# Shared expert with channels as rows, added to h at once, with the routing steps between its products

## The edit

The shared expert is now made with channels as partitions: gate and up are each two halves of 128 hidden channels over all 512 tokens, and down is eight tiles of 128 channels over 512 tokens. VectorE adds each of these, times its g2 column, to `K.h` at once, so that no shared rows are copied, turned or stored. TensorE's order becomes: gate half 0, counting, first half of up half 0, sorting, its second half, places, gate half 1, lists 0 and 1, up half 1, lists 2 and 3, down. Both `total_rows` and `other_rows` are cleared at the start by GpSimd, the gathers into the buffers that lie over `K.u` wait for the last up product, and one scratch row buffer of the four in `X.y` is carved on its own.

```diff
--- before.py
+++ after.py
@@ -1116,16 +1116,14 @@
         self.sel = [K.carve(NT, P) for _ in range(2)]
         self.rhs = [K.carve(NT, 6) for _ in range(2)]
         self.info = [K.carve(8) for _ in range(self.TURN)]
-        self.shared_y = [K.u[:, 2 * t:2 * t + 2, :].rearrange("p a b -> p (a b)") for t in range(NT)]
-        self.x_rows = [K.carve(D) for _ in range(NT)] + self.shared_y
+        self.x_rows = [K.carve(D) for _ in range(NT)] + \
+            [K.u[:, 2 * t:2 * t + 2, :].rearrange("p a b -> p (a b)") for t in range(NT)]
         self.xT = [K.carve(KD, P) for _ in range(2)]
         self.chosenT, self.scoreT = (self.xT[n].rearrange("p a b -> p (a b)")[0:E_ALL, 0:T] for n in range(2))
         self.act, self.hid = [K.carve(F_E) for _ in range(2)], [K.carve(F_E) for _ in range(2)]
         self.hidT = [K.carve(2, P) for _ in range(2)]
-        last = K.carve(D)
-        self.act += [last[:, n * F_E:n * F_E + F_E] for n in (0, 1)]
-        self.hid += [last[:, n * F_E:n * F_E + F_E] for n in (2, 3)]
-        self.y = [K.carve(D) for _ in range(2)] + [last, K.sq_both[:, :]]
+        self.y = [K.carve(D) for _ in range(3)] + [K.sq_both[:, :]]
+        self.shared_act, self.shared_hid = (self.y[n].rearrange("p (j t) -> p j t", t=T) for n in (1, 2))
         self.ring = [K.carve(2048) for _ in range(6)] + [slot[:, :] for slot in K.W.slots]
 
     def part(self, r, n, rows, cols):
@@ -1393,6 +1391,59 @@
 
 
 
+def shared_gate_pe(K, q, w0, j):
+    pe, w = K.nc.tensor, K.W.tile(w0 + 1, KD, F_E)
+    pe.wait_ge(*K.W.here(w0 + 1))
+    K.bank(2 * j, q.act, "shared gate", j)
+    products(pe, K.psum[:, 2 * j, :], column_terms(w, j, K.u)) \
+        .then_inc(*(q.pe.tick("shared gate", 0) if j == 0 else K.W.left(w0 + 1, q.pe)))
+
+
+def shared_up_pe(K, q, w0, j, ks):
+    pe, w = K.nc.tensor, K.W.tile(w0 + 2, KD, F_E)
+    if ks[0] == 0:
+        pe.wait_ge(*K.W.here(w0 + 2))
+        K.bank(2 * j + 1, q.dve, "shared hid", j)
+    for k in ks:
+        ins = pe.matmul(K.psum[:, 2 * j + 1, :], w[:, k, j * P:(j + 1) * P], K.u[:, k, :], start=k == 0, stop=k == KD - 1)
+    if ks[-1] == KD - 1:
+        ins.then_inc(*(q.pe.tick("shared up", 0) if j == 0 else K.W.left(w0 + 2, q.pe)))
+
+
+def shared_down_pe(K, X, q, w0):
+    pe, w = K.nc.tensor, K.W.tile(w0 + 3, 2, D)
+    pe.wait_ge(*K.W.here(w0 + 3))
+    for j in range(2):
+        pe.wait_ge(*q.dve.at("shared hid", j))
+    for k in range(KD):
+        K.bank(k % 4, q.dve, "shared h", k)
+        products(pe, K.psum[:, k % 4, :], column_terms(w, k, X.shared_hid, 2)) \
+            .then_inc(*(q.pe.tick("shared y", k) if k < KD - 1 else K.W.left(w0 + 3, q.pe)))
+
+
+def shared_act(K, X, q, w0, j):
+    act = K.nc.scalar
+    act.wait_ge(*(q.pe.at("shared gate", 0) if j == 0 else q.pe.at("w", w0 + 1)))
+    act.activation(X.shared_act[:, j, :], K.psum[:, 2 * j, :], ACT.Silu).then_inc(*q.act.tick("shared gate", j))
+
+
+def shared_hid_dve(K, X, q, w0, j):
+    dve = K.nc.vector
+    dve.wait_ge(*q.act.at("shared gate", j))
+    dve.wait_ge(*(q.pe.at("shared up", 0) if j == 0 else q.pe.at("w", w0 + 2)))
+    dve.tensor_tensor(X.shared_hid[:, j, :], K.psum[:, 2 * j + 1, :], X.shared_act[:, j, :], ALU.mult) \
+        .then_inc(*q.dve.tick("shared hid", j))
+
+
+def shared_h_dve(K, q, w0, k):
+    dve = K.nc.vector
+    dve.wait_ge(*(q.pe.at("shared y", k) if k < KD - 1 else q.pe.at("w", w0 + 3)))
+    dve.scalar_tensor_tensor(K.h[:, k, :], K.psum[:, k % 4, :], K.mod[:, 40 + k:41 + k], K.h[:, k, :], ALU.mult, ALU.add) \
+        .then_inc(*q.dve.tick("shared h", k))
+
+
+
+
 def select_dve(K, X, q, b):
 
     dve, n, parts = K.nc.vector, b % 2, BLOCKS[b]
@@ -1435,13 +1486,13 @@
                 .then_inc(*(q.dve.tick("add lists", b) if i == len(parts) - 1 else q.dve.tick()))
 
 
-def gather_pool(K, X, q, b):
+def gather_pool(K, X, q, b, w0):
 
     pool = K.nc.gpsimd
     if b < NT:
         pool.wait_ge(*K.u_stored.at(NT - 1))
     elif b < X.AHEAD:
-        pool.wait_ge(*K.shared_stored.at(NT - 1))
+        pool.wait_ge(*q.pe.at("w", w0 + 2))
     else:
         pool.wait_ge(*q.pe.at("turn", b - X.AHEAD, 1))
     pool.wait_ge(*q.dve.at("gather list", b))
@@ -1576,7 +1627,7 @@
     if e:
         pool.wait_ge(*K.added.at(e - 1))
     else:
-        pool.wait_ge(*K.shared_stored.at(NT - 1))
+        pool.wait_ge(*K.cleared.at("all_in"))
     n = 1
     if len(parts) > 1:
         pool.wait_ge(*q.dve.at("add lists", e))
@@ -1596,37 +1647,21 @@
 
 
 def moe_pe(K, X, q, qu, w0):
-    pe = K.nc.tensor
-    wg, wu, wd = K.W.tile(w0 + 1, KD, F_E), K.W.tile(w0 + 2, KD, F_E), K.W.tile(w0 + 3, 2, D)
     router_pe(K, X, q, qu, w0)
     rows_pe(K, X, q)
-    pe.wait_ge(*K.W.here(w0 + 1))
-    pe.wait_ge(*K.W.here(w0 + 2))
-    for t in range(NT):
-        K.bank(t, q.dve, "shared hid", t)
-        products(pe, K.psum[:, t, 0:F_E], [(tile(K.u[:, k, :], t), wg[:, k, :]) for k in range(KD)]) \
-            .then_inc(*(q.pe.tick() if t < NT - 1 else K.W.left(w0 + 1, q.pe)))
-        products(pe, K.psum[:, t, F_E:2 * F_E], [(tile(K.u[:, k, :], t), wu[:, k, :]) for k in range(KD)]) \
-            .then_inc(*(q.pe.tick("shared up", t) if t < NT - 1 else K.W.left(w0 + 2, q.pe)))
+    shared_gate_pe(K, q, w0, 0)
     count_pe(K, X, q)
-    pe.wait_ge(*K.W.here(w0 + 3))
-    for t in range(NT):
-        pe.wait_ge(*q.dve.at("shared hid", t))
-        K.bank(7, q.dve, "shared hidT", t)
-        transposes(K, [(tile(K.psum[:, 7, :], j), X.hid[t][:, j * P:(j + 1) * P]) for j in range(2)]) \
-            .then_inc(*q.pe.tick("shared hidT", t))
-        if t == 1:
-            sort_pe(K, X, q)
-        if t == 3:
-            places_pe(K, X, q)
-        pe.wait_ge(*q.dve.at("shared hidT", t))
-        for half in range(2):
-            b = 2 * (t % 2) + half
-            K.bank(b, q.act, "shared y", t, half)
-            products(pe, K.psum[:, b, :], [(X.hidT[t % 2][:, j, :], wd[:, j, half * 512:half * 512 + 512]) for j in range(2)]) \
-                .then_inc(*(q.pe.tick("shared y", t, half) if (t, half) != (NT - 1, 1) else K.W.left(w0 + 3, q.pe)))
-    for b in range(4):
-        list_pe(K, X, q, b)
+    shared_up_pe(K, q, w0, 0, range(0, 4))
+    sort_pe(K, X, q)
+    shared_up_pe(K, q, w0, 0, range(4, 8))
+    places_pe(K, X, q)
+    shared_gate_pe(K, q, w0, 1)
+    list_pe(K, X, q, 0)
+    list_pe(K, X, q, 1)
+    shared_up_pe(K, q, w0, 1, range(0, 8))
+    list_pe(K, X, q, 2)
+    list_pe(K, X, q, 3)
+    shared_down_pe(K, X, q, w0)
     turn_pe(K, X, q, 0)
     gate_up_pe(K, X, q, 0)
     turn_pe(K, X, q, 1)
@@ -1641,22 +1676,12 @@
             list_pe(K, X, q, ahead)
 
 
-def shared_event(q, name, t, w):
-    return q.pe.at(name, t) if t < NT - 1 else q.pe.at("w", w)
-
-
 def moe_act(K, A, X, q, before, w0):
     act = K.nc.scalar
     router_act(K, A, X, q, before, w0)
-    for t in range(NT):
-        act.wait_ge(*shared_event(q, "shared up", t, w0 + 2))
-        act.activation(X.act[t], K.psum[:, t, 0:F_E], ACT.Silu).then_inc(*q.act.tick("shared gate", t))
+    shared_act(K, X, q, w0, 0)
     count_act(K, X, q)
-    for t in range(NT):
-        for half in range(2):
-            act.wait_ge(*(q.pe.at("shared y", t, half) if (t, half) != (NT - 1, 1) else q.pe.at("w", w0 + 3)))
-            act.activation(X.shared_y[t][:, half * 512:half * 512 + 512], K.psum[:, 2 * (t % 2) + half, :], ACT.Copy) \
-                .then_inc(*q.act.tick("shared y", t, half))
+    shared_act(K, X, q, w0, 1)
     turn_act(K, X, q, 0)
     gate_act(K, X, q, 0)
     turn_act(K, X, q, 1)
@@ -1672,24 +1697,20 @@
     dve = K.nc.vector
     router_dve(K, X, q, before)
     rank_dve(K, X, q)
-    for t in range(NT):
-        dve.wait_ge(*q.act.at("shared gate", t))
-        dve.tensor_tensor(X.hid[t], K.psum[:, t, F_E:2 * F_E], X.act[t], ALU.mult).then_inc(*q.dve.tick("shared hid", t))
-    for t in range(NT):
-        if t >= 2:
-            dve.wait_ge(*(q.pe.at("shared y", t - 2, 1)))
-        dve.wait_ge(*q.pe.at("shared hidT", t))
-        dve.tensor_copy(X.hidT[t % 2].rearrange("p a b -> p (a b)"), K.psum[:, 7, 0:F_E]) \
-            .then_inc(*q.dve.tick("shared hidT", t))
-        if t == 1:
-            sort_dve(K, X, q)
+    sort_dve(K, X, q)
+    shared_hid_dve(K, X, q, w0, 0)
     places_dve(K, X, q)
-    for b in range(2):
-        select_dve(K, X, q, b)
-    for b in range(4):
-        list_dve(K, X, q, b)
-        if b + 2 < 4:
-            select_dve(K, X, q, b + 2)
+    select_dve(K, X, q, 0)
+    select_dve(K, X, q, 1)
+    list_dve(K, X, q, 0)
+    select_dve(K, X, q, 2)
+    list_dve(K, X, q, 1)
+    select_dve(K, X, q, 3)
+    shared_hid_dve(K, X, q, w0, 1)
+    list_dve(K, X, q, 2)
+    list_dve(K, X, q, 3)
+    for k in range(KD):
+        shared_h_dve(K, q, w0, k)
     extra_places_dve(K, X, q)
     hid_dve(K, X, q, 0)
     for b in range(NB):
@@ -1705,24 +1726,20 @@
             list_dve(K, X, q, ahead)
 
 
-def moe_pool(K, X, q, before):
+def moe_pool(K, X, q, before, w0):
```

(19 more changed lines are left out.)

## The program it belongs to

```python
def moe_ffn(u, w_router, router_bias, we_gate, we_up, we_down, ws_gate, ws_up, ws_down):
    Bsz, S, D = u.shape
    N = Bsz * S
    uf = u.reshape(N, D)
    scores = jax.nn.sigmoid((uf @ w_router).astype(jnp.float32))
    choice = scores + router_bias.astype(jnp.float32)
    ...
    _, top_e = lax.top_k(masked, TOP_K)
    wts = jnp.take_along_axis(scores, top_e, axis=1)
    wts = wts / jnp.sum(wts, axis=-1, keepdims=True) * ROUTED_SCALE
    ...
    def expert_block(args):
        toks, ws, e = args
        xb = u_pad[toks]
        hid = jax.nn.silu(xb @ we_gate[e]) * (xb @ we_up[e])
        return (hid @ we_down[e]) * ws[:, None]
    ...
    shared = (jax.nn.silu(uf @ ws_gate) * (uf @ ws_up)) @ ws_down
    return (routed + shared).reshape(Bsz, S, D)

# in first_block, after the mixing branches:
        u2 = modulate(rmsnorm(h, norm_ffn_g[l]), sh2, sc2)
        h = h + g2[:, None, :] * moe_ffn(u2, ...)
```

## Baseline

| what | value |
|---|---|
| median of 3 runs | 2849.17 us (2845.86 to 2850.69) |
| the profiled execution, its own time | 2855.84 us |
| its span in the trace | 2854.5 us |
| mean granted TensorE clock | 0.975 |
| TensorE (PE) busy | 2666.0 us, 93% |
| VectorE (DVE) busy | 1038.5 us, 36% |
| ScalarE (ACT) busy | 704.4 us, 25% |
| GpSimd (POOL) busy | 166.2 us, 6% |
| chain that ended last, by engine | PE 11%, DVE 4%, ACT 2% |
| queue of the loads (q1) | 368.47 MB, 32.9% of 16 engines' span |

### One profiled run, no edit

One profiled execution on the slowest core, in us unless ns is written; L12 is line 12 of the kernel. 1 busy time (PEld: TensorE's weight loads), 2 busy tenths in 40 slices (PEclk: granted clock), 3 DMA queues, 4 the chain that ended last, 5 costly groups with the idle time before them and its releaser, 6 DMA issues. The chain is left out here.

```text
span 2854.5 us, 41743 instructions
## 1 busy us (share of the span) xinstructions
PE 2666.0 (93%) x17096; PEld 1560.1 (55%) x17096; DVE 1038.5 (36%) x2273; ACT 704.4 (25%) x1148; POOL 166.2 (6%) x128
## 2 busy tenths in 40 slices
PE   8999999999999899998989699999999989999897
PEld 3666665344446566565756434457885435455443
DVE  4566565322212322121221251037773123434412
ACT  2333332100002111111111111245552222333421
POOL 0000000000000122222222100000000000000000
PEclk9999999999999899999999899999998999999999
DMA  6221211233331889999998613411102121111100
GB/s 258 111 96 74 89 52 48 107 133 133 137 131 60 348 310 384 342 393 396 336 397 326 249 63 125 157 62 44 48 30 98 62 82 60 41 48 60 52 30 30
DMA packets 81997, 428.12 MB, mean 150 GB/s; under 512 B 16240, under 2 KB 16752, under 8 KB 39184
## 3 DMA queue, kind: packets, MB, share of 16 engines
q1 hardware_dynamic: 53872, 368.47, 32.9%
q0 software_dynamic: 18096, 37.80, 5.2%
q10 hardware_dynamic: 9840, 19.17, 1.8%
HBM read 394.88 MB, written 58.79 MB: 159 GB/s over the span
## 5 line engine op out<-in xcount | busy, mean ns | idle before, releaser
L281 PE MATMUL psum_all<-u,weights 128*128 128x512 f32 x976 | 426.2, 593 | 0.0
L281 PE MATMUL psum_all<-big,weights 128*128 128x512 f32 x704 | 310.8, 596 | 7.1 <-DVE big L953 6.4
L281 PEld LDWEIGHTS psum_all<-u,weights 128*128 128x128 f32 x976 | 183.6, 190 | 219.4 <-issue 219.0
L281 PEld LDWEIGHTS psum_all<-big,weights 128*128 128x128 f32 x704 | 134.4, 191 | 177.3 <-issue 176.3
L2018 PE MATMUL psum_all<-big,weights 128*128 128x512 f32 x512 | 225.3, 600 | 6.1 <-DVE big L2133 4.9
L1491 PE MATMUL psum_all<-weights,big 128*64 128x256 f32 (+2 forms) x1296 | 194.3, 404 | 10.9 <-DMA weights<-t_experts 10.8
L1491 PE MATMUL psum_all<-big 128*32 128x256 f32 (+2 forms) x1648 | 195.4, 382 | 7.3 <-DMA big<-t_experts 5.8
L2018 PEld LDWEIGHTS psum_all<-big,weights 128*128 128x128 f32 x512 | 97.3, 192 | 133.3 <-issue 127.7
L1491 PEld LDWEIGHTS psum_all<-weights,big 128*64 128x64 f32 (+2 forms) x1296 | 135.2, 150 | 54.3 <-issue 20.3
L1491 PEld LDWEIGHTS psum_all<-big 128*32 128x32 f32 (+2 forms) x1648 | 136.7, 132 | 41.5 <-issue 10.2
L281 PE MATMUL psum_all<-weights,u 128*128 128x256 f32 x640 | 139.6, 379 | 0.0
(11 more groups left out here) (389 smaller groups left out, 3427.2 us busy)
## 6 DMA issues: line engine op xcount, KB each, us to landing
big<-t_experts SPq DMA_DIRECT2D x96, 1024.0 KB
weights<-t_experts SPq DMA_DIRECT2D x96, 1024.0 KB
weights<-t_ada SPq DMA_DIRECT2D x24, 1024.0 KB, 6.9
weights<-t_rkvg SPq DMA_DIRECT2D x16, 1024.0 KB, 8.1
rwkv_inputs<-big ACTq DMA_DIRECT2D x48, 256.0 KB, 2.0
big<-rwkv_inputs SPq DMA_DIRECT2D x8, 1280.0 KB, 7.1
weights<-t_x SPq DMA_DIRECT2D x8, 1024.0 KB, 5.0
weights<-t_BC SPq DMA_DIRECT2D x8, 1024.0 KB, 5.1
```

Source lines behind the costliest of these rows:

```text
L281: last = pe.matmul(out, lhsT, rhs, start=n == 0, stop=n == len(terms) - 1)
```

## Timing with the edit

New time over old: 0.9964, so close to no change.

The kernel with the change took 2840.21 us (median of 8 runs, 2834.2 to 2851.26), the kernel before 2850.29 us beside it (8 runs, 2845.86 to 2858.16). The ratio is 0.9964 with a 95% interval of 0.9946 to 0.9982: 10.1 us less, between 5 and 15.

The account below looks back on a forecast made before the run. TensorE was taken to set the pace through a chain of dependences. Its steps, laid end to end from 898, end near 952, block 0 begins 10 us earlier, 13 us in all after its gate and up: 2836 us, range 2827 to 2844.

Parts of the forecast that it names:

- The sum: TensorE's shared-expert products and routing steps laid end to end from 898 us, ending near 952; block 0 begins 10 us earlier.
- The terms it lists: TensorE's shared stage: gate half 7, counting 2, half of up 3.5, sorting 2, up 3.5, places 3, gate 7, lists and up 11, down 14.
- its 13 us: First routed block: its gate and up products end near 960.5 instead of 973.96 us, 13 us earlier in all.
- The clock: First routed block: its start ran at 0.50 of the clock after TensorE's idle stretch, which continuous work avoids.
- the down term: Shared expert's down products on TensorE: still about 14.5 us, entered as 14 when the steps were laid end to end.
- What was said to go: Shared expert: hidden transposes and waits between them go; products shrink by nothing, gate and up about 27.5 us, down about 14.5.
- The loads' lead: Expert loads start near 914 instead of 937 us; these 23 us add little, as the ring of twelve buffers is full from 1000.
- the later waits merely move along: Routed blocks: loads wait for TensorE with the twelve buffers full, so later waits for experts only shift; no size given.
- The strongest way to the other side: First routed blocks: held weight buffer stalls in-order loads, TensorE waits, its clock drops, eating 13 us and a little more: 2852 us.

## Afterwards

### Why the prediction was right, and where a step of it missed

**The main cause.** The time fell because counting, sorting, places and lists now stand between the shared expert's products, which cover the waits of these steps, keep TensorE's clock up, and have the first gather landed before it is needed. TensorE's waits between the first shared product and the end of the stage fell from 4.0 to 0.7 us, and the first gather was issued at 929.08 instead of 952.94 us. With the shared expert's new form kept and these steps put behind its gate and up products, the kernel took 2851.17 us, a ratio to the kernel before of 0.9999 (0.9987 to 1.0012). With the old form kept and the steps put between its products, it took 2835.78 us, ratio 0.9947 (0.9934 to 0.9959). With the change it was 0.9964 (0.9946 to 0.9982). From the first shared product to ScalarE's copy of the last routed block it took 687.1 to 688.6 us in the three profiled kernels with steps between the products (the change, the change with its loads held back, the old form), and 698.2 to 701.2 us in the three without (the kernel before, the same with three unneeded products more, the new form with the steps behind).

**The sum.** The prediction laid TensorE's steps end to end from the first shared product at 898 us, had the shared work end near 952, and expected the first routed block 10 us earlier and the block behind it 13 us earlier, 2836 us in all. The terms it lists add to 53 us, which gives 951; measured were 55.0, and 1.5 of the 2.0 us between lie in the down products, put at 14 and measured 15.5 from their start to the first turn. The other terms came within about 0.3 us each. The 905.9 us at which the prediction has the router's choice finished is the end of the tokens' weights; the choice was ready at 904.1, and nothing in the sum hangs on the difference. In the trace the first routed block comes 8.8 us earlier (953.39 against 962.22) and the one behind it 11.8 us (962.21 against 973.96), or 12.3 when the different start of the stage is taken off. These 12.3 us consist of 4.4 for the stage itself (from the first shared product to its end 59.4 us before, when the last list ended, and 55.0 now), 4.95 for the wait for the gather, and 3.0 for the first routed block's turn and products, which ran at half clock before (1.97 to 1.04 us and 9.24 to 7.20 us). The prediction carried its 13 us to the end in full. In the pair of profiles 10.7 us of the 12.3 were left at the last routed copy, and the median fell by 10.1 us, with an interval of 5 to 15 us that holds 13 as well.

**The clock.** The prediction said that the first routed block ran at half clock after the idle stretch, and that continuous work avoids this. The cost was there and went with the change: with three unneeded products put into that wait, and nothing else changed, the first block's products took 7.20 instead of 9.24 us and the block behind it came 2.7 us sooner. But the idle stretch had not made the clock fall. In the kernel before the granted clock was 0.68 from 954 to 958 us and 0.50 from 958 on, the last list took 1.84 us where the one ahead of it took 1.03, and the wait of 4.95 us began only at 957.3. The clock fell in the lists and stayed low through the wait. The Trainium skill ("TensorE: Matmul & The Clock Gate", section "Loop structure matters more than you think") sets products that follow each other without a break against a loop that waits for a transfer ahead of its products and so runs them at the lower clock. The trace agrees in part: the products behind the wait did start at 0.50 of full speed, the lower level of 1.2 GHz, granted from 960 to 965 us, but the clock was there before the wait.

Nor does work almost without gaps avoid such a fall. These windows of the kernel after (us, TensorE busy and count, weight loads, VectorE, ScalarE, GpSimd, clock, traffic share, GB/s) show one in the shared down products:

```profile
932.00:938.00 6.00, 5.65 (x26) 3.44 (x26) 1.52 (x7) 0.00 (x0) 0.00 (x0) 1.00 1.01 412
938.00:942.00 4.00, 4.00 (x7) 1.62 (x7) 1.60 (x7) 0.00 (x0) 1.98 (x2) 0.61 1.03 424
```

The clock fell shortly before 939, 1 us into the down products and behind two lists, groups of four products (eight records) of 4 columns with 0.35 us between them. The down products took 15.70 us where the four groups before the change had taken 3.70, 3.70, 3.70 and 3.65, 14.75 in all. That is most of what the down term was short of.

**What was said to go.** The prediction said that the products do not shrink and that the hidden transposes and the waits between the groups go. The first is right at equal clock: the down products are 32 records of 512 columns in either form, and a gate half takes 7.03 us, as a token tile's gate and up had (7.07 in the old form with the steps between). The waits went too, from 4.0 to 0.7 us, but by the order and not by the form: the old form with the steps between its products has 0.3 us of them there. The transposes went as well, some 0.4 us four times, and this brought nothing that can be seen: the old form with interleaved steps, which keeps the transposes, ScalarE's copies and the stores, got from the first shared product to the block behind the first in 62.65 us, and the changed kernel needs 63.81.

**The loads' lead.** The prediction gave the loads' earlier start (914.57 instead of 937.15 us) little worth, since the ring of buffers is full from 1000 us on and the loads then wait for TensorE. The worth was judged rightly, but the lead ended much earlier, at the first buffer still in use: ten loads went out ahead, the eleventh and twelfth waited for the buffer of the down weights until 954.32, 55.9 us after the first shared product, where the kernel before had issued them after 53.5 us (951.34). With the loads alone held back to 937.14 the kernel took 2840.01 us, and TensorE reached every early block at the same distance from the first shared product (63.81 us for block 1). That the later waits merely move along is right in the pair of profiles up to the twelfth block, which is 13.5 us earlier; at the last it is 10.7. Between these two TensorE waited longer for experts, 31.8 us in all against 27.2 before, which is more than the 2.8 us given back. Whether that belongs to the change stays open: the run with the three added products, whose order is that of the kernel before, took 468.0 us from the twelfth block's copy to the last, the kernel before 462.3 and the changed kernel 465.2, so that two executions of one order differ by more than what was given back.

**The strongest way to the other side**, to no gain at all, was that the buffer held by the down weights would stall the loads and TensorE with them. The first half happened: the last two loads of the first twelve were issued at 954.32, as these lines of the kernel after show,

```profile
954.32 1.47 SPq L1161 DMA_DIRECT2D weights<-t_experts  x2
959.68 13.73 SPq L1161 DMA_DIRECT2D big<-t_experts  x6
```

and the transfers all but stood still from 946 to 954 (25 GB/s from 946 to 948, then 0). TensorE did not wait: the ten loads issued before covered it, and its products for block 0 and 1 began behind ScalarE's copies alone, 0.74 us after the turns.

### What to carry to other kernels

Where a chain of small dependent steps on several engines stands beside a block of independent products, put the steps between the products: here this was worth the whole 0.4 to 0.5%. Making the same products in another shape, with transposes, copies and stores gone, added nothing that could be measured: with the steps between the products the old shape took 2835.78 us and the new one 2840.21. Look ahead of each idle stretch of TensorE and behind it too, for the lower clock there has a cost of its own (about 3 us behind a wait of 4.95 us here), and it may have fallen before the stretch begins. An earlier start of a queue is worth counting only up to the first buffer that is still in use.

### What the runs showed of the hardware

The clock fell where TensorE was almost never idle. In the changed kernel the granted clock was 0.61 from 938 to 942 us, with gaps of only 0.35 us ahead of it, behind two lists of four products of 4 columns each. In the kernel before it fell at about 955.4 us, in the fourth such list, with gaps of 0.34, 0.85 and 0.82 us between them. With the routing steps behind the gate and up products it was 0.92 from 930 to 934 us, with gaps of 0.93 us ahead of the sorting and 0.88 behind it, and 0.50 from 934 to 950, in the products of 64 columns of the places and in the four lists; the same places and lists took 3.23 and 4.0 us at full clock and 6.24 and 7.4 at half. In the old form with one list ahead of each 3.7 us down group the clock stayed at 1.00 from 932 to 952 us. Which of these differences decides is not shown.

The first four gathers of 128 rows landed 16.7 to 18.3 us after their issue in the kernel before, while stores of 512 KB and experts' loads were under way, and after 8.1 to 9.0 us in the changed kernel; with the loads held back it was 4.4 to 11.5 us. Stores and loads alone do not explain the long times, since with the steps between the products of the old form, which has both, it was 5.2 to 9.3 us. The cause stays open.
